# Laying out anew the opening of a fused transformer-block kernel

**Profile.** How to read it: one execution, slowest core, us unless ns; L and a number is a source line. 1 busy time by engine, 2 the same in 40 slices (tenths; PEclk the granted TensorE clock), 3 DMA queues, 4 the chain that set the end, 5 groups by cost and what they waited for, 6 DMA issues and landing times. The chain is left out here.

```text
span 990.0 us, 12989 instructions; the slowest of 8 cores (977.9 to 990.0 us)
## 1 busy us (share of the span) xinstructions
PE 869.3 (88%) x4884; PEld 718.0 (73%) x4884; DVE 700.0 (71%) x1040; ACT 419.6 (42%) x694; POOL 401.6 (41%) x203
## 2 busy tenths in 40 slices
PE   3578999999997899898897985998878799999995
PEld 0145777777783666566897984687768799999994
DVE  3848598888967799996977887577260679988003
ACT  3555466656533222220523104355224375766432
POOL 1444303030010278782234102232135187987982
PEclk9959999999999899999898987699989799999998
DMA  8942030210124232225457872122525065566651
GB/s 224 293 172 85 21 96 23 69 59 28 58 86 172 86 107 88 82 94 177 169 138 221 244 253 79 49 73 91 195 86 166 20 208 178 173 189 179 185 171 43
DMA packets 53318, 126.96 MB, mean 128 GB/s; under 512 B 6073, under 2 KB 11713, under 8 KB 53256
## 3 DMA queue, kind: packets, MB, share of 16 engines
q1 hardware_dynamic: 46930, 113.95, 36.2%
q10 hardware_dynamic: 6326, 12.18, 4.1%
HBM read 118.30 MB, written 5.77 MB: 125 GB/s over the span
## 5 line engine op out<-in xcount | busy, mean ns | idle before, releaser
L1256 POOL TENSOR_TENSOR ring_w_lo<-ring_w_raw,ring_w_hi 128x1024 fp32r<-128x1024 f32 x74 | 180.2, 2451 | 85.1 <-ACT ring_w_hi L1251 84.4
L315 POOL TENSOR_TENSOR front_xsum<-front_xsum,front_sq 128x512 f32<-128x512 f32 (+1 forms) x35 | 47.0, 1342 | 179.9 <-ACT front_sq L499 176.0
L131 PE MATMUL front_bank<-front_act_hi,front_w_hi 128*128 128x512 f32 x256 | 111.6, 436 | 9.1 <-DVE front_act_lo L683 9.1
L131 PE MATMUL up_acc<-ffn_hi,ring_w_hi 128*128 128x258 f32 x352 | 101.1, 287 | 8.2 <-DVE ffn_lo L2284 5.7
L1251 ACT ACTIVATE ring_w_hi<-ring_w_raw 128x1024 fp32r<-128x1024 f32 x74 | 77.8, 1055 | 60.0 <-DMA ring_w_raw<-in_w_down 31.8
L132 PE MATMUL front_bank<-front_act_lo,front_w_hi 128*128 128x512 f32 x256 | 102.3, 399 | 0.0
L133 PE MATMUL front_bank<-front_act_hi,front_w_lo 128*128 128x512 f32 x256 | 102.2, 399 | 0.0
L132 PE MATMUL up_acc<-ffn_lo,ring_w_hi 128*128 128x258 f32 x352 | 100.6, 286 | 0.0
L133 PE MATMUL up_acc<-ffn_hi,ring_w_lo 128*128 128x258 f32 x352 | 100.4, 285 | 0.0
L1016 PE MATMUL hy_own<-hy_x_own,hy_w_own 128*128 128x260 f32 x320 | 76.0, 394 | 5.8 <-DMA hy_w_own<-in_w_in 5.8
L1016 PEld LDWEIGHTS hy_own<-hy_x_own,hy_w_own 128*128 128x128 f32 x320 | 62.5, 196 | 23.2 <-DMA hy_w_own<-in_w_in 7.4
(11 more groups left out here) (377 smaller groups left out, 2349.6 us busy)
## 6 DMA issues: line engine op xcount, KB each, us to landing
ring_w_raw<-in_w_up SPq DMA_DIRECT2D x44, 512.0 KB, 3.6
loc_wm_and_sum<-in_w_mod SPq DMA_DIRECT2D x64, 256.0 KB, 3.9
ring_w_raw<-in_w_down SPq DMA_DIRECT2D x22, 512.0 KB, 3.5
hy_w_own<-in_w_in SPq DMA_DIRECT2D x20, 512.0 KB, 4.1
front_wm<-in_w_mod SPq DMA_DIRECT2D x8, 1024.0 KB, 16.2
x_group<-in_x SPq DMA_DIRECT2D x24, 256.0 KB, 3.0
att_bias<-in_rpb SPq DMA_DIRECT2D x16, 288.0 KB, 2.8
front_w_raw<-in_w_in SPq DMA_DIRECT2D x8, 512.0 KB, 12.9
```

What stands on the lines that cost most here:

```text
L131: nc.tensor.matmul(out, w_hi, x_hi, start=first, stop=False)
L315: nc.gpsimd.tensor_tensor(out, out, sq[:, k % 2, 0:width(g)], ALU.add).then_inc(x_used, 1)
L1256: self.nc.gpsimd.tensor_tensor(self.lo[:, slot, :, :], self.raw[:, slot, :, :] if there is None else there, self.hi[:, slot, :, :].bitcast ...
```

**Timings so far.**

| what | before |
|---|---|
| median of 3 runs | 998.13 us |
| profiled execution: its time | 991.74 us |
| profiled execution: span of the slowest core shown | 990.0 us |
| spans of the 8 cores | 977.9 to 990.0 us |
| granted TensorE clock, 8 cores | 0.941 to 0.952 of full |
| TensorE (PE) busy over the span | 869.3 us (88%) |
| VectorE (DVE) busy | 700.0 us (71%) |
| ScalarE (ACT) busy | 419.6 us (42%) |
| GpSimd (POOL) busy | 401.6 us (41%) |

**Reference program.**

```python
D_MODEL, SEQ, CTX_LEN, D_HYENA, FILTER_HIDDEN, N_MOD = 1024, 2048, 256, 512, 64, 6
def adaln(cvec, w, b, n_chunks):
    m = (jax.nn.silu(cvec) @ w + b)[:, None, :]
    return jnp.split(m, n_chunks, axis=-1)
def hyena_filter(L, w1, b1, w2, b2, w3, b3, sin_freq, decay):
    ...
    h = jnp.sin(sin_freq[0] * (z @ w1 + b1))
    h = jnp.sin(sin_freq[1] * (h @ w2 + b2))
    h = (h @ w3 + b3).reshape(L, 2, D_HYENA)
    h = (h * jnp.exp(-t[:, None, None] * jnp.abs(decay)[None])).astype(jnp.float32)
    k_circ = jnp.concatenate([h[:, 0], jnp.zeros((1, D_HYENA), jnp.float32), h[:0:-1, 1]], axis=0)
    return k_circ / jnp.sum(jnp.abs(k_circ), axis=0, keepdims=True)
...
sh_mix, sc_mix, g_mix, sh_ffn, sc_ffn, g_ffn = adaln(c, w_mod[layer], b_mod[layer], N_MOD)
h = modulate(rmsnorm(x, norm_mix_pre[layer]), sh_mix, sc_mix)      # x * (1 + scale) + shift
q, k, v, hy, gl = split_proj(h @ w_in_l + b_in_l)
...
y_hy = hyena_branch(hy, hy_conv_w[layer], hy_conv_b[layer], hyena_filter(seq_lat, *filt_params), hy_skip[layer])
```

**Modification.** The eight pieces of the modulation are fetched in another order and by halves of the contraction: first the columns for the first four activation tiles (shift and scale), then those for the last four. The first two pieces now stand ahead of the first token group in the queue, and each of the first five pieces has a buffer of its own. The weights of four jobs are fetched before the second half of the modulation. The squares of the first token group are summed by TensorE straight into columns instead of by GpSimd adds. After the first half of the modulation, the first half of the contraction (four steps) of four jobs is run; then come the third modulation group, six filter tiles, the fourth group, and then the second halves of the four jobs. The other 26 tiles are spread over jobs 4 to 27. VectorE now reduces the last quarter of the second sine layer after the first four activation tiles.

```diff
-    WM = 4
+    MOD_SLOT = (0, 1, 2, 3, 4, 1, 2, 3)
+    MOD_ORDER = (0, 2, 1, 3)
+    FIRST_JOBS, EARLY_TILES = 4, 6
...
         def tiles_at(j):

-            if not 0 <= j < TILE_JOBS:
+            if not FIRST_JOBS <= j < TILE_JOBS:
                 return range(0)
-            return range(j * N_TILES // TILE_JOBS, (j + 1) * N_TILES // TILE_JOBS)
+            first, last = (EARLY_TILES + (n - FIRST_JOBS) * (N_TILES - EARLY_TILES) // (TILE_JOBS - FIRST_JOBS) for n in (j, j + 1))
+            return range(first, last)
...
@@ block.sync
+            for n in range(2):
+                load_mod(n)
             for h in range(2):
                 half_k = slice(KD // 2 * h, KD // 2 * h + KD // 2)
                 sp.dma_start(x_group[:, half_k, :], d["x"][half_k, :, ds(0, BANK)].rearrange("k p t -> p k t")).then_inc(x0_in[h], 16)
-            for n in range(6):
+            for n in range(2, 4):
                 load_mod(n)
-            for c in range(OUTER):
+            for c in range(2):
                 ring.load(sp, c, d["w_in"][U0 + c])
...
+            for c in range(2, FIRST_JOBS):
+                ring.load(sp, c, d["w_in"][U0 + c])
+            for n in range(4, 6):
+                load_mod(n)
...
             for n in range(6, 2 * MOD_GROUPS):
                 load_mod(n)
-            for c in range(OUTER, CHUNKS):
+            for c in range(FIRST_JOBS, CHUNKS):
                 ring.load(sp, c, d["w_in"][U0 + c])
@@ block.gpsimd
-            add_squares(0)
@@ block.tensor
-            for c in range(2):
+            for c, chunks in enumerate((range(5), range(5, KD))):
                 pe.wait_ge(layer, c + 1)
                 filter_layer(1, c)
-            mean_square(0)
-            for g in range(1, MOD_GROUPS):
-                modulation(g)
+                for k in chunks:
+                    pe.wait_ge(x_sq, k + 1)
+                    for m in range(PER):
+                        last = nc.tensor.matmul(ms[:, ds(SQ_COL + PER * k + m, 1)], sq_and_sum[:, k % 3, ds(P * m, P)], core.mean[:, 0:1], start=True, stop=True)
+                    last.then_inc(x_used, 1)
+            pe.wait_ge(x_used, KD)
+            pe.sem_inc(ms_done, 1)
+            modulation(1)
             pe.wait_ge(eps_added, 1)
-            for g in range(MOD_GROUPS - 1):
+            for g in range(2):
                 flip_rows(g)
             spread_rms(0)
-            flip_rows(MOD_GROUPS - 1)
+            pe.wait_ge(argument, 4)
+            for k in range(KD // 2):
+                pe.wait_ge(act_lo_done, k + 1)
+                for j in range(FIRST_JOBS):
+                    if k == 0:
+                        pe.wait_ge(ring.ready, j + 1)
+                    step(j, k)
+            modulation(2)
+            for n in range(EARLY_TILES):
+                tile(n)
+            modulation(3)
+            pe.wait_ge(mod_done, 1)
+            for g in range(2, MOD_GROUPS):
+                flip_rows(g)
...
             for j, (g, c) in enumerate(jobs):
-                if c >= OUTER:
+                if g == 0 and j < FIRST_JOBS:
+                    for k in range(KD // 2, KD):
+                        if j == 0:
+                            pe.wait_ge(act_lo_done, k + 1)
+                        last = step(j, k)
+                    last.then_inc(mm_done, 1)
@@ block.scalar
+            modulation(1)
+            root(0)
+            for k in range(KD // 2):
+                high(0, k)
+                if k + 1 < FIRST_JOBS:
+                    ring.split_hi(act, k + 1)
+            unshift(1, 1)
             act.wait_ge(const_in, 16 * 8)
             nc.scalar.activation(decay[:, :, :], decay[:, :, :], ACT.Abs).then_inc(decay_abs, 1)
-            modulation(1)
-            sine(1, 0)
+            sine(1, 1)
             modulation(2)
...
+            for n in range(EARLY_TILES + 2):
+                if n < EARLY_TILES:
+                    decays(n)
+                if n >= 2:
+                    finish_tile(n - 2)
             modulation(3)
-            for c in range(OUTER):
-                ring.split_hi(act, c)
-            for k in range(KD):
+            for k in range(KD // 2, KD):
                 high(0, k)
-                if OUTER + k < CHUNKS:
-                    ring.split_hi(act, OUTER + k)
+                ring.split_hi(act, k)
@@ block.vector
+            add_eps(0)
+            invert(0)
+            dve.wait_ge(ident_in, 16)
+            diagonal(0)
+            columns(0)
+            dve.wait_ge(spread, 1)
+            group_zero(0)
+            turn_count(1, 1)
+            reduce(1, 1)
+            clamp(1, 1)
+            for n in range(EARLY_TILES):
+                filter_tile(n)
+                if n:
+                    add(n - 1)
+            add(EARLY_TILES - 1)
+            columns(1)
+            group_zero(1)
```

More of the change, by code:

```diff
@@ L161, in under @@
                 return [t.enter_context(nc.sbuf_tensor(f"front_{name}", shape, F32)) for name, shape in tensors]
-        z, wm = under(("z", [2 * FEATS, half]), ("wm", [P, WM, KD // 2, BANK]))
+        half_group = [P, KD // 2, BANK]
+        pair = [P, SLOTS_X - KD, BANK]
+        z, mod_1, rows_a, mod_0, mod_2, rows_b = under(("z", [2 * FEATS, half]), ("mod_1", half_group), ("rows_a", pair),
+                                                       ("mod_0", half_group), ("mod_2", half_group), ("rows_b", pair))
+        mod_rows = (rows_a[:, 0, :], rows_a[:, 1, :], rows_b[:, 0, :], rows_b[:, 1, :])
         act_hi, act_lo = sb("act_hi", [P, SLOTS_X, BANK], F32R), sb("act_lo", [P, SLOTS_X, BANK], F32R)
@@ L193, in front_phase @@
         x_in = [sem(f"x_in{k}") for k in range(KD)]
-        wm_in = [sem(f"wm_in{m}") for m in range(WM)]
+        wm_in = [sem(f"wm_in{m}") for m in range(max(MOD_SLOT) + 1)]
         kc_stored = [sem(f"kc_stored{b}") for b in range(2)]
@@ L278, in _ @@
                 sp.dma_start(x_group[:, half_k, :], d["x"][half_k, :, ds(0, BANK)].rearrange("k p t -> p k t")).then_inc(x0_in[h], 16)
-            for n in range(6):
+            for n in range(2, 4):
                 load_mod(n)
-            for c in range(OUTER):
+            for c in range(2):
                 ring.load(sp, c, d["w_in"][U0 + c])
+            for s in range(2):
+                sp.dma_start(decay[:, s, :], d["decay"][s:s + 1, :].partition_broadcast(P)).then_inc(const_in, 16)
+            sp.dma_start(neg_t[:, :, :], d["neg_t"]).then_inc(const_in, 16)
+            sp.dma_start(drop[:, :, :], d["drop"]).then_inc(const_in, 16)
+            for c in range(2, FIRST_JOBS):
+                ring.load(sp, c, d["w_in"][U0 + c])
+            for n in range(4, 6):
+                load_mod(n)
+            sp.wait_ge(w3_zeroed, 1)
+            for s in range(2):
+                sp.dma_start(w3[rows[s], s, :], d["filt_w3"][:, ds(D_HYENA * s, D_HYENA)]).then_inc(const_in, 16)
+                at = FILTER_HIDDEN * (1 - s)
+                sp.dma_start(w3[at:at + 1, s, :], d["filt_b3"][s:s + 1, :]).then_inc(const_in, 16)
             for n in range(6, 2 * MOD_GROUPS):
                 load_mod(n)
-            for c in range(OUTER, CHUNKS):
+            for c in range(FIRST_JOBS, CHUNKS):
                 ring.load(sp, c, d["w_in"][U0 + c])
@@ L350, in flip_rows @@
                 for n in range(PER):
-                    c = PER * g + n
-                    last = nc.tensor.matmul(ms[:, ds(MOD_COL + 2 * c, 2)], mod_row[:, ds(P * c, P)], core.corec[:, FOLD:FOLD + 2], start=True, stop=True)
+                    c = PER * MOD_ORDER[g] + n
+                    last = nc.tensor.matmul(ms[:, ds(MOD_COL + 2 * c, 2)], mod_rows[g][:, ds(P * n, P)], core.corec[:, FOLD:FOLD + 2], start=True, stop=True)
                 last.then_inc(mod_flip, 1)
@@ L429, in _ @@
                     pe.sem_inc(act_used, 1)
-                for n in (*(tiles_at(j - 1) if c == OUTER - 1 else ()), *tiles_at(j)):
+                for n in (*(tiles_at(j - 1) if g and c == OUTER - 1 else ()), *tiles_at(j)):
                     tile(n)
@@ L451, in _ @@
             act.dma_start(core.ident[:, :], d["ident"]).then_inc(ident_in, 16)
[L452 to L461, removed]
             def take(n, c):
@@ L489, in square @@
                 src = x_group[:, k, 0:width(g)]
+                if g == 0:
+                    if k >= 3:
+                        act.wait_ge(x_used, k - 2)
+                    nc.scalar.activation(sq_and_sum[:, k % 3, :], src, ACT.Square).then_inc(x_sq, 1)
+                    return
                 if k == 0:
-                    if g:
-                        act.wait_ge(ms_done, g)
+                    act.wait_ge(ms_done, g)
                     nc.scalar.activation(xsum[:, 0:width(g)], src, ACT.Square).then_inc(x_used, 1)
                     return
[L495 to L498, removed]
+                act.wait_ge(x_used, KD * g + (k - 1 if k >= 3 else 0))
                 nc.scalar.activation(sq[:, k % 2, 0:width(g)], src, ACT.Square).then_inc(x_sq, 1)
@@ L507, in modulation @@
```

(123 more changed lines are left out.)

69 lines of the change are left out of this document (29 added, 40 removed).

**Effect.** The kernel needs nearly the same time, 0.5% more.

The kernel after takes 1001.9 us, the median of 12 runs, against 998.17 us for 12 runs of the kernel before on the same chip. The ratio after to before is 1.005, with a 95% interval of 1.0025 to 1.0074: it is slower by 4 to 5 us (3.7 us between the medians, 5 us by the ratio, which leaves out executions in which a die ran at a lower clock). The prediction was 995 us, a gain of about 3 us.

The account below looks back on a forecast made before the run. TensorE was taken to set the front phase's end, by the work left when it runs dense. A gain of 1 us by job 0's end plus 2 us added made about 3 us: 995 us, range 986 to 1002.

Parts of the forecast that it names:

- the likeliest band: Whole kernel: a time within 1% of the kernel before, given a chance of 0.75.
- First products at about 46 us: Opening: half the modulation, 4 MB less at 290 GB/s, saves about 14 us, so first products start at about 46 us.
- 14 us for 4 MB less of data: Opening, modulation fetch: waiting for half of the 8 MB, at 290 GB/s, saves about 14 us.
- The first half done at 62 us: First halves of four jobs: 48 half-job matmuls, held back by weight splits and activation tiles, end at 62 us.
- The waits for weight splits: First halves of four jobs: four weight splits at 2.81 us each hold back the first products.
- The middle stretch in series: Between the halves: sine quarter (5 us), third modulation group, six tiles, fourth group, flips and columns in series, until about 85 us.
- the six tiles, put at about 12 us: Between the halves: six filter tiles of about 2 us each through three engines.
- Job 0 ends near 96 us: End of job 0: near 96 us with 60 matmuls and six tiles done, standing for about 87.5 us before.
- a gain of 1 us here: End of job 0: 96 us stands for about 87.5 us, against about 88.4 us before, a gain of 1 us.
- The term of four times 2.8 us for the second activation half: Before job 0's end: the second four activation tiles again need four times 2.8 us.
- I add 2 us: Later jobs: GpSimd without squares frees VectorE's reductions and fewer tiles compete, a further gain of 2 us.
- The rival that was named: Middle stretch: three-engine chain with TensorE at half clock ends 8 us later, about 1003 us; no chance of its own given.

**Why the prediction was wrong.**

**The outcome.** The changed kernel was forecast at 995 us, 3 us faster, and took 1001.9 us against 998.17 us. By the ratio it is slower by 0.5% (0.25 to 0.74%). The time lay inside the forecast range of 986 to 1002 us, barely, and within 1%, the likeliest band, but on the other side.

**The main cause.** The opening was cut in two, and TensorE, which works 97% of the time once the projection runs, had to be fed from a standing start twice. In the mean of 8 cores the first product came 17.8 us earlier (50.8 us instead of 68.6 us). But from the first product to the end of job 0 the cores needed 48.1 us instead of 19.6 us, and only 7.9 us of that was work moved forward (12 matmuls, six tiles). That loses 20.6 us. Another 1.2 us were lost behind job 0, and the last product came 4.1 us later. The 20.6 us are 13.2 us in the gap between the halves (18.4 us from the last first-half product to the next product, less 5.2 us of tiles), 7.7 us in the second ramp (10.4 us for 2.7 us of matmuls), and -0.3 us in the first ramp against the old one. These parts are read from the traces.

**What the runs showed of it.** Two parts of the loss were taken away one by one, and either is as large as the 4.1 us by which the front phase grew. With the weight splits of jobs 4 to 7 moved out of the second ramp, the stretch from first to last product fell from 249.1 to 244.3 us and the time to 0.9987 of the kernel before (0.9969 to 1.0005). With the squares of the second token group made one job earlier the stretch fell to 245.0 us; the ratio, 1.0023 (0.9995 to 1.0051), can't be told from that of the changed kernel. With both the stretch fell to 240.6 us, with the last product at 290.3 us, on another chip, where the kernel before has 295.8 us. So the front phase with a cut opening would have gained some 5 us, had its second ramp and its first column sum been fed in time; as built it lost. That the whole kernel would then gain isn't shown: with both moves its times ran from 997.0 to 1058.49 us. The largest part, the gap, was filled or emptied of tiles but never taken away; a kernel that fetches the modulation in the new order and doesn't cut the jobs in two was not run.

**"First products at about 46 us": missed by 4.8 us.** The sum names one term, 14 us for 4 MB less of data, and 14 us off the old 68.59 us give 54.6 us. The other 8.6 us have no term: they are right only if the work from the last modulation piece to the first product, 14.2 us before (54.39 to 68.59 us), shrinks to some 5.6 us. On core 3 it took 9.6 us, and it began at 43.06 us, where 14 us off 54.39 us give 40.4 us. The data did arrive in time: the second modulation group's matmuls at 41.38 us waited for no transfer. Ahead of them stands a chain through TensorE itself, busy 24.50 of 27 us from 24 to 51 us with the clock at 0.68 of full. The 64 small loads and matmuls of the squares aren't what can be saved in it: with these given back to GpSimd the first product came at 52.2 us in the mean, no earlier.

**The first half done at 62 us: the ramp was sized too small by 3.3 us.** Forecast were 16 us from the first product, measured 19.3 us in the mean. The waits for weight splits were foreseen; that TensorE would stay at its lower level of 1.2 GHz behind these waits into the dense matmuls, up to 64.4 us on core 3, was not. There a step of three matmuls took 1.28 us instead of 0.68 us. Three such steps are 2 us of the 3.3 us, by an estimate from these figures.

**The middle stretch in series: too pessimistic.** From the first halves' end to the second columns the forecast gave 23 us; it took 15.4 us in the mean (70.1 to 85.5 us). The reduction of the last sine quarter ran under the first-half products, and the six tiles, put at about 12 us, took 8.7 us (74.0 to 82.7 us on core 3). Removing the tiles from the gap shortened it by 8.8 us but didn't shorten the whole stretch from first to last product (249.1 us): spread as before the change, it was 248.1 us, and packed over 24 jobs 258.5 us with a time of 1014.53 us, since jobs with two tiles make TensorE wait for VectorE.

**"Job 0 ends near 96 us": nearly right as a sum of errors.** In the mean it is 98.9 us (50.8 + 48.1), the four errors being +4.8, +3.3, -7.6 and, from the second columns to job 0's end, +2.4 us (13.4 us for a forecast of 11 us), where the matmuls behind the last low part ran at half clock. The nearness is luck. Less the 7.9 us of moved work, 98.9 us stands for 91.0 us, and the kernel before stood at 88.2 us (68.6 + 19.6). Forecast was a gain of 1 us here, measured a loss of 2.8 us. The term of four times 2.8 us for the second activation half was right in kind and size: with GpSimd's splits beside them, VectorE's low parts took 2.2 to 2.84 us, all but the first.

**"I add 2 us" for a freed GpSimd and fewer tiles: the step with the wrong sign.** The first four jobs, half done ahead of time, follow each other twice as fast, while the next group's seven GpSimd adds still take 10.1 us. The column sum then held TensorE for 3.1 us on every core, and 6 to 13 matmuls behind it ran at half clock. So 1.2 us were lost instead of 2 us gained. Moving the squares one job earlier removed the long wait, and the part behind job 0 fell from 201.4 to 197.4 us. That is 2.8 us below the 200.2 us that the kernel before would have needed, so a gain of the forecast's size was there and the wait more than used it up; whether it came from the freed GpSimd or the fewer tiles isn't shown. The forecast costed the jobs' work but never asked what else had been hidden under their old length.

**The rival that was named** was a middle chain 8 us longer, giving 1003 us. The time came near to it, but not that way: the middle was shorter than forecast.

**What to carry to other kernels.**

Starting the bounding engine earlier is worth only what it is kept fed with: count the work done at the moment when it runs dense for good, not the moment of its first instruction, and count one ramp for each time that it has to be fed anew. When jobs are shortened or moved forward, list the helpers that ran under their old length (here seven adds of one group) and move their start by the same amount. Work of a second engine that slows the engine on the path (here weight splits beside low parts) belongs in a stretch where that engine idles.

**What the runs showed of the hardware.**

- VectorE's low part (two SBUF operands, 128x512) took 0.75 us alone and 2.20 to 2.84 us while GpSimd split weights; the scaling instruction between them, whose second tensor lies in PSUM, stayed at 0.73 us. ScalarE's weight split isn't the cause: the first low part ran beside one of these and took 0.75 us. The Trainium skill, GPSIMD Engine Reference, "Key points", says that GpSimd shares its SBUF interfaces with VectorE and contends with its instructions in a 2-port mode or with two SBUF inputs; the trace agrees, with a factor of about three to nearly four.
- After idling 3.1 us at 115.7 us and doing eight one-column loads and matmuls, TensorE ran 13 matmuls at half clock on core 3 (0.50 granted from 120 to 125 us). With the squares one job earlier the wait in the same place was 0.44 us and the clock stayed at 1.00 there. The Trainium skill, TensorE: Matmul & The Clock Gate, "What's actually happening", gives the two levels 1.2 and 2.4 GHz, by how busy the engine has been; the trace shows both, at 0.43 and 0.227 us for a 512-column product. Besides these the trace shows 0.81 of full for 14 us on core 1, with the squares one job earlier and TensorE never idle. A short wait is no safeguard: in the kernel before, a wait of 0.97 us at the same sum on core 1 was followed by 0.50 as well, for some 3.4 us:

```profile
110.48 1.05 PE L364 MATMUL front_bank<-mean,front_xsum 128*128 128x1 f32 x8 [0.97 <-POOL front_xsum L315]
...
112.00:114.00 2.00, 2.00 (x7) 1.51 (x6) 1.57 (x7) 1.44 (x2) 0.00 (x0) 0.50 0.00 0
```

- Relieving TensorE need not bring its first product forward: with the squares of the first group given back to GpSimd TensorE was busy 7.3 us less from 24 to 51 us on core 3, yet the first product came at 52.2 us in the mean of 8 cores, where 50.8 us was measured with the 64 small loads and matmuls.
